# A decoder block with 32 experts on one core: router logits in transposed column tiles, and one group of filler matmuls left out

**Profile.** One profiled execution on the slowest core, in us unless ns is written; L12 is line 12 of the kernel. 1 busy time (PEld: TensorE's weight loads), 2 busy tenths in 40 slices (PEclk: granted clock), 3 DMA queues, 4 the chain that ended last, 5 costly groups with the idle time before them and its releaser, 6 DMA issues.

```text
span 1094.8 us, 11483 instructions
## 1 busy us (share of the span) xinstructions
PE 1030.2 (94%) x4972; PEld 491.8 (45%) x4972; DVE 249.3 (23%) x580; ACT 105.9 (10%) x238; POOL 21.6 (2%) x28
## 2 busy tenths in 40 slices
PE   9999999999999999998989898989899899999896
PEld 8888886333333333333333333333333333333332
DVE  2422123312131212120303122121212131312021
ACT  2131012001010100000000001010000000000012
POOL 2000002000000000000000000000000000000010
PEclk9999999999999999999999999999899899999998
DMA  9804986999999999999999999999999999999994
GB/s 336 306 1 164 428 368 221 424 429 433 417 421 430 430 433 429 430 432 430 432 430 433 430 431 435 427 432 429 431 430 433 429 424 427 427 427 428 427 416 171
DMA packets 36271, 429.99 MB, mean 393 GB/s; under 512 B 5835, under 2 KB 7548, under 8 KB 19068
## 3 DMA queue, kind: packets, MB, share of 16 engines
q1 hardware_dynamic: 31760, 427.04, 92.4%
q10 hardware_dynamic: 4156, 1.14, 0.5%
q0 software_dynamic: 304, 1.06, 0.3%
HBM read 428.17 MB, written 1.06 MB: 392 GB/s over the span
## 4 chain that ended last, share of the span: by engine, by line
PE 77%; DMA 18%; issue 2%; ACT 1%; DVE 1%; POOL 0%; POOLq 0%; SPq 0%; DVEq 0%; ACTq 0%
PE bank L1016 28%; PE bank L1099 21%; DMA ring<-in_w_down 18%; PE bank L770 9%; PE bank L999 5%; PE bank L951 4%; PE bank L878 3%; PE bank L980 2%; PE bank L990 1%; PE bank L784 1%; ACT h_buf L679 1%; PE bank L738 1%; PE bank L906 0%; PE bank L794 0%; PE bank L893 0%
## 5 line engine op out<-in xcount | busy, mean ns | idle before, releaser
L1016 PE MATMUL bank<-ring,z_buf 128*64 128x512 f32 x2048 | 455.4, 599 | 15.5 <-issue 14.8
L1016 PEld LDWEIGHTS bank<-ring,z_buf 128*64 128x64 f32 x2048 | 148.6, 138 | 305.1 <-issue 304.9
L1099 PE MATMUL bank<-ring,h_buf 128*64 128x512 f32 x1024 | 237.6, 618 | 36.6 <-DMA ring<-in_w_down 24.4
L1099 PEld LDWEIGHTS bank<-ring,h_buf 128*64 128x64 f32 x1024 | 78.6, 142 | 173.9 <-issue 157.9
L770 PE MATMUL bank<-h_buf,ring 128*128 128x256 f32 x336 | 75.7, 380 | 0.0
L1439 DVE COPY y<-bank 128x256 f32<-128x256 f32 x32 | 12.1, 420 | 267.7 <-PE bank L1099 267.7
L951 PEld LDWEIGHTS bank<-u_buf,m_buf 128*128 128x128 f32 x512 | 59.7, 192 | 22.8 <-issue 22.7
L770 PEld LDWEIGHTS bank<-h_buf,ring 128*128 128x128 f32 x336 | 63.5, 190 | 8.8 <-issue 0.2
L951 PE MATMUL bank<-u_buf,m_buf 128*128 128x128 f32 x512 | 65.5, 281 | 0.0
L1389 DVE TENSOR_TENSOR z_buf<-bank,g2x 128x512 f32<-128x512 f32 (+1 forms) x33 | 22.3, 675 | 173.3 <-PE bank L951 172.2
L999 PE MATMUL bank<-y,u_buf 128*128 128x512 f32 (+1 forms) x132 | 58.0, 581 | 0.5 <-DVE y L1439 0.5
(11 more groups left out here) (190 smaller groups left out, 415.3 us busy)
## 6 DMA issues: line engine op xcount, KB each, us to landing
ring<-in_w_up SPq DMA_DIRECT2D x44, 4096.0 KB, 24.5
ring<-in_w_down SPq DMA_DIRECT2D x22, 4096.0 KB, 21.4
ring<-in_w_up SPq DMA_DIRECT2D x34, 2048.0 KB, 26.2
ring<-in_w_down SPq DMA_DIRECT2D x14, 2048.0 KB, 30.1
ring<-in_w_up SPq DMA_DIRECT2D x12, 1024.0 KB, 9.9
ring<-in_w_in SPq DMA_DIRECT2D x5, 2048.0 KB, 23.6
ring<-in_w_down SPq DMA_DIRECT2D x10, 1024.0 KB, 30.5
ring<-in_w_out SPq DMA_DIRECT2D x2, 2048.0 KB, 17.4
```

Of the source, the lines that this page charges most:

```text
L1016: ins = nc.tensor.matmul(up_banks[j][e * SLOTS:(e + 1) * SLOTS, :], xgT[:, k, e * SLOTS:(e + 1) * SLOTS], w[e].rearrange("p (k n) -> p k n ...
L1099: ins = nc.tensor.matmul(down_banks[n][e * SLOTS:(e + 1) * SLOTS, :], hidT[:, k, e * SLOTS:(e + 1) * SLOTS], w[e], start=(k == 0), stop=(k ...
```

**Timings so far.**

| | us |
|---|---|
| median of 3 runs | 1096.48 (1096.37 to 1096.61) |
| profiled execution, device time | 1096.68 |
| its span in the profile | 1094.8 |
| TensorE busy | 1030.2 (94%) |
| VectorE busy | 249.3 (23%) |
| ScalarE busy | 105.9 (10%) |
| DMA, mean rate over the span | 392 GB/s |

**Computes.**

```python
x = x + mixed @ w_out[l]
h = rmsnorm(x, norm2_g[l])
logits = h @ w_router + b_router              # 256 x 32
top_vals, top_idx = lax.top_k(logits, 4)
gates = scatter of softmax(top_vals)          # 256 x 32
for e in range(32):
    act = clamped_swiglu(h @ w_up[e] + b_up[e])            # w_up[e]: 1024 x 2048
    out = out + gates[:, e:e + 1] * (act @ w_down[e] + b_down[e])
x = rmsnorm(x + out, final_g)
```

**Patch.** The logits are computed transposed. The router's 32 columns of one chunk are the stationary side, all 256 tokens move, and four chunks are put into four bands of 32 output partitions of the same bank. This is done twice (chunks 0 to 3 after chunk 5 of the out projection; chunks 4 to 7 when the last chunk is in x1T), and the second adds to the first. The result, `parts`, has 128 partitions (4 bands of 32 experts) by 256 tokens; VectorE copies it to SBUF. Two matmuls per execution (`add_logits`), with 128 tokens of `parts` stationary and `ident_e` (four 32x32 identities stacked) moving, sum the four bands and turn the result to tokens by experts. `add_logits` is placed after the squares and ahead of most of `turn_back`. VectorE gets one copy more, and its wait for the logits moves behind the reciprocal. In the last pass the four unread matmuls and the wait in front of them are left out.

```diff
+        parts = y[:, 0:SEQ]
...
-            def logits_part(c):
-                pe.wait_ge(x1T_ready, c + 1)
+            def logits_parts(half):
+
+                pe.wait_ge(x1T_ready, 4 * half + 4)
+                for j in range(NJ):
+                    ins = nc.tensor.matmul(logit_bank[j * E:(j + 1) * E, 0:SEQ], w_rt[:, 4 * half + j, :], x1T[:, 4 * half + j, :],
+                                           start=(half == 0), stop=(half == 1), skip_group_check=True)
+                return ins
+
+            def add_logits():
+
+                pe.wait_ge(parts_copied, 1)
                 for t in range(TT):
-                    ins = nc.tensor.matmul(logit_bank[:, t * E:(t + 1) * E], x1T[:, c, t * P:(t + 1) * P], w_rt[:, c, :],
-                                           start=(c == 0 and t == 0), stop=(c == KD - 1), skip_group_check=True)
+                    ins = nc.tensor.matmul(logit_bank[:, SEQ + t * E:SEQ + (t + 1) * E], parts[:, t * P:(t + 1) * P], ident_e[:, :],
+                                           start=True, stop=True)
                 return ins
...
-                if c == 1:
+                if c == 5:
                     pe.wait_ge(w_rt_ready, 1)
-                if c >= 1:
-                    logits_part(c - 1)
+                    logits_parts(0)
             begin("back0")
             pe.wait_ge(x1sq_added, KD - 2)
             squares_part(sq_sum, True)
-            logits_part(KD - 1).then_inc(logits_done, 1)
+            logits_parts(1).then_inc(parts_done, 1)
             pe.wait_ge(deal_ready, 1)
             turn_back(0, [0])
             pe.wait_ge(x1sq_ready, KD)
             squares_part(x1sq[1], False).then_inc(unit_done, 2)
+            add_logits().then_inc(logits_done, 1)
             turn_back(0, [1, 2, 3]).then_inc(unit_done, 1)
...
-                    if split and kk == 2:
-                        pe.wait_ge(added, g * 4)
-                        keep_warm(gather_bank, 4)
...
-            dve.wait_ge(logits_done, 1)
+            dve.wait_ge(parts_done, 1)
+            nc.vector.tensor_copy(parts, b[:, 0:SEQ]).then_inc(parts_copied, 1)
             dve.wait_ge(std_ready, 2 * TT)
             nc.vector.reciprocal(rstd[:, 0:TT], std[:, 0:TT]).then_inc(rstd_ready, TT)
+            dve.wait_ge(logits_done, 1)
             dve.wait_ge(rstd_ready, 2 * TT)
-            nc.vector.scalar_tensor_tensor(logits[:, 0, :], b[:, 0:E], rstd[:, 0:1], b_rt[:, :], ALU.mult, ALU.add)
+            nc.vector.scalar_tensor_tensor(logits[:, 0, :], b[:, SEQ:SEQ + E], rstd[:, 0:1], b_rt[:, :], ALU.mult, ALU.add)
```

More of the change, by code:

```diff
@@ L272, in hybrid_block_kernel @@
         begun, begun_copied, logits_done = sem("begun"), sem("begun_copied"), sem("logits_done")
+        parts_done, parts_copied = sem("parts_done"), sem("parts_copied")
         third_landed = [sem("third0_landed"), sem("third1_landed")]
@@ L1335, in _ @@
             b = bank[UNIT["logits"] % 8]
-            dve.wait_ge(logits_done, 1)
+            dve.wait_ge(parts_done, 1)
+            nc.vector.tensor_copy(parts, b[:, 0:SEQ]).then_inc(parts_copied, 1)
             dve.wait_ge(std_ready, 2 * TT)
             nc.vector.reciprocal(rstd[:, 0:TT], std[:, 0:TT]).then_inc(rstd_ready, TT)
+            dve.wait_ge(logits_done, 1)
             dve.wait_ge(rstd_ready, 2 * TT)
-            nc.vector.scalar_tensor_tensor(logits[:, 0, :], b[:, 0:E], rstd[:, 0:1], b_rt[:, :], ALU.mult, ALU.add)
-            ins = nc.vector.scalar_tensor_tensor(logits[:, 1, :], b[:, E:2 * E], rstd[:, 1:2], b_rt[:, :], ALU.mult, ALU.add)
+            nc.vector.scalar_tensor_tensor(logits[:, 0, :], b[:, SEQ:SEQ + E], rstd[:, 0:1], b_rt[:, :], ALU.mult, ALU.add)
+            ins = nc.vector.scalar_tensor_tensor(logits[:, 1, :], b[:, SEQ + E:SEQ + 2 * E], rstd[:, 1:2], b_rt[:, :], ALU.mult, ALU.add)
             empties(ins)
```

**After the run.** The kernel needs nearly the same time, 0.19% less.

Timed against the kernel before (20 runs each): 1094.57 us after (1093.92 to 1095.47), 1096.64 before, ratio 0.9981 with a 95% interval of 0.9974 to 0.9987. That is 2.07 us less (0.19%); forecast was 1094.2, which was 2.3 less than the median known then. The profiled execution took 1094.49 us (span 1092.6) against 1096.68 (span 1094.8), 2.19 less.

The account below looks back on a forecast made before the run. The prediction took the weight stream, full from the router to the last pass, as the bound. Router 1.48 plus fillers 0.84 gave 2.32 us less, a forecast of 1094.2 us, with 8 in 10 between 1093.6 and 1095.8.

Parts of the forecast that it names:

- The bound: Router to last pass: the weight stream is full, so an earlier pass 0 start carries to the end one for one.
- The group: Router logits: four bands run at once, so each four-band group costs 0.64 us, 0.43 work plus 0.21 around it.
- T: End of chunk 7 of the out projection, at 167.99 us before; forecast to come 2.02 us earlier.
- two of the rivals: Four-band group: two bands at a time, 1094.6 us, one in ten; or one by one, 1096.3 us, 7 in 100.
- From T to pass 0: Router after chunk 7: ranks start at 5.90 us instead of 5.36, 0.54 lost, leaving the router a net 1.48.
- The fillers: Last pass, ahead of the third up group: leaving out the unread matmuls gains 0.84 us, between 0 and 0.99.
- The margin at the landing: Last pass, third up group: its second load lands at 1048.27, TensorE would wait from 1048.21; about 0.12 us is eaten.
- hidden by the transfer: Last pass: loads of the third group or first tail land later, the 0.84 us goes; 1095.0 us, 13 in 100.
- The first tail: Last pass's down projection: this transfer lands at 1073.79, needed at 1074.9; 0.84 us earlier leaves 0.27.
- The sum: Whole kernel: router 1.48 plus fillers 0.84 gives 2.32 us less, a median of about 1094.2 us.
- The clock: Pass 0 or last pass: TensorE's granted clock falls, costing 2.7 us; 1096.9 or 1099.6 us, 5 in 100.

Follow-up runs that it names:

- experiment 3: Changed kernel with 20 more unread matmuls ahead of pass 0's first gather: 1098.66 us, ratio 1.0016 to the kernel before.
- experiment 4: Changed kernel with all chunks' logits in one band of 32 output partitions instead of four side by side: 1097.19 us, ratio 1.0006 to the kernel before.
- experiment 7: Changed kernel without the five unread matmuls behind the last pass's first turn of the hidden rows: 1096.86 us, ratio 0.9997 to the kernel before.
- experiment 8: Changed kernel with the last pass's four unread matmuls back, the five behind its first turn left out: 1097.83 us, ratio 1.0011 to the kernel before.
- experiment 1: Kernel before with only the logits' part of the change, the last pass's four unread matmuls kept: 1095.37 us, ratio 0.9985 to the kernel before.

**Why the prediction was right, step by step.**

*The bound.* That the start of pass 0 sets the end was the step on which most hung. It holds to 0.3 us over a shift of 4.35 (experiment 3). That the stream is what carries it shows where TensorE loses 1.69 us in the pass before the last: the start of the last pass moves by 0.04 us (see the last section).

*The group.* I took 0.64 for each four-band group, 0.43 of work and 0.21 around it, from the row bands. In the loop it was 0.76, so T came 1.90 earlier and not 2.02. The second, which starts after TensorE has stood idle, took 167.34 - 166.77 = 0.57. That four bands run at once, which no row before could show for output columns, is settled by experiment 4 (1.85 us in one band, 0.56 in four), and with it two of the rivals. The Trainium skill (TensorEngine Tiling (Array Packing), Key Properties) says that a change of tiling mode drains the engine. The rows agree with that: the group between two runs of full-width matmuls costs 0.19 more than the one that meets a drained engine. No run separates the drain from what else such a change may cost.

*From T to pass 0.* 0.54 was to be lost, 0.48 was. The ranks start at 5.83 (5.90 forecast), the copy ends at 1.87 (1.96), `add_logits` starts at 1.94 (2.02), the mask is ready at 5.16 (5.1 to 5.2). TensorE sets the ranks. Net 1.42 for 1.48: both errors are in the size of the group and partly cancel.

*The fillers.* 0.84 forecast, 0.84 in the profile. The margin at the landing was read rightly from the earlier trace rows, but as a number with one value. It moves: the transfer took 42.6 us before and 42.9 in the changed kernel's profile, where it landed at 1047.15 and the turn started at 1047.22, 0.12 after the second up group; this is the size that was forecast. The distance between the two up groups is 7.43 to 7.73 us in the profiles without the fillers and with the order as in the change, and 8.32 or 8.33 in those with them, so their going brings between 0.6 and 0.9. The rival "hidden by the transfer" is true for 0.1 to 0.4 of the 0.99 us. The first tail landed at 1072.48 in the changed kernel's profile, 0.46 us ahead of its use by the forecast's count, where 0.27 was forecast.

*The sum.* 2.32 forecast; 2.19 in the profiled execution, 2.07 in the medians, whose interval is some 0.7 us to either side. In the profiles the gain is made up of 1.42 at the start of pass 0, 0.30 lost up to the last pass, 0.84 by the fillers (the down projection is 1.96 earlier, not 2.3 as forecast), and some 0.2 gained behind the issue of the output, which is again 1.96 earlier (1086.51 instead of 1088.47). The 0.30 and the 0.2 are no terms of the prediction. Both lie within what single profiles of these kernels differ by, and they nearly cancel: that 2.19 came out so near to 2.32 is in part luck. The mis-sized terms that the runs do show are the group in the loop, 0.12 us too cheap, and the landing, which takes up to 0.25 us more in other profiles. The likeliest time lay on the border of 0.2%, and the result fell on its lower side; the 20 runs give an interval clear of 1.

*The clock.* I gave it 5 in 100 because the change adds 0.25 us of idle and removes work between full groups. It did not fall: in the window from 1062 to 1072 the granted clock of the changed kernel is 1.00. Its 20 times lie within 1.55 us of each other, too, so a fall of this size in a part of them is unlikely. Experiments 7 and 8 support the reason: the four fillers stood before 14 us of dense matmuls and, by the times, held nothing; the five behind them stand in a gap and are worth 2 us. The 2.7 us for a fall, from a row in mid-stream, was too much for this place: 1.69 in the profile and about 2 in the medians.

**What to carry to other kernels.**

A filler matmul is judged by what stands around it: ahead of a full group it costs its length less what a landing would have cost there (0.6 to 0.9 of 0.99 us here), in a gap it costs nothing and may hold the clock of what follows. Small output dimensions are worth putting side by side in bands when the extra pass through another engine can be covered by work already in TensorE's list; here the placement of one line decides over nearly half of the router's gain. Where a stream of weights bounds most of the time, find the point that starts it, and check by a delay put there on purpose that the end moves with it.

**What the runs showed that I had not expected.**

In experiment 7 the clock fell to half after gaps of 0.68, 1.49 and 0.77 us with short work between them, and in no profile where the 1.49 was cut to 0.38 by ten records of filler. The kernel of experiment 8 has these gaps too (0.67, 1.50 and 0.77), and kept the full clock in at least one execution of eleven. A single gap of 2.0 us in the pass before the last does either. In the changed kernel's profile the granted clock is 1.00 behind it, in that of experiment 1 it is 0.50 from 1019 to 1021:

```profile
1017.89 7.09 PE L1108 MATMUL bank<-ring,h_buf 128*64 128x512 f32 x32 [2.02 <-DMA ring<-in_w_down]
```

```profile
1017.72 8.78 PE L1111 MATMUL bank<-ring,h_buf 128*64 128x512 f32 x32 [2.03 <-DMA ring<-in_w_down]
```

The 1.69 us more cost next to nothing there: the next group would have waited 1.60 us for its weights, as it does in the changed kernel's profile, and starts 9.79 us after the row shown where it starts 9.75 after it with the full clock.

The distance from the start of pass 0 to the start of the last pass, over 850 us and 15 passes, repeats to 0.6 us, and T scatters by more than that (165.60 to 166.93): so more of the scatter between profiled executions, which a small gain has to be seen through, is made before the router than behind it.
